# Latent projection of a hybrid mixer: rotated position columns in the queries' product, paired nope keys, eight banks

## The diff under test

The q weights gain 32 columns per head and slice: the rope columns, swapped by halves and with the sign of the rotation. One product of 128 rows then holds q and its rotated part, and VectorE forms the rope rows from the bank (three operations, two of them with the bank as an input, the last with both). The nope keys of two heads come from one product of 128 rows, so k has 4 units; ScalarE copies the two halves apart. All eight banks go round. The rotation of the key stays a matmul and moves with its three VectorE operations ahead of the transposes and splits. Angles and their sines are formed on 64 partitions. The weights of k are loaded in four pieces of 64 columns per head. The splits of k's and v's weights move to units 2 and 4 on ScalarE and heads 3 and 5 on VectorE. The squares begin at index 10 and not 9, and the root stays at index 19, which is now the last of 20 units. The attention's small tiles move to another place in SBUF.

```diff
@@ -2886,7 +2886,7 @@
     C2 = round((two_pi - C1) * 2 ** 21) / 2 ** 21
     C3 = two_pi - C1 - C2
     MAGIC = 1.5 * 2 ** 23
-    R = slice(NOPE, QKD)
+    ANGLES_OF = slice(NOPE, P)
 
     SILU, ANGLES, DT, DT_EXP, DT_SUM, DT_LN, SINES, DT_END = CB + 2, CB + 3, CB + 2, CB + 5, CB + 7, CB + 7, CB + 10, CB + 9
     CONSTS = CB + 6
@@ -2921,8 +2921,9 @@
             pool.dma_start(conv_b[:, :], dram["conv_b_2"]).then_inc(loads, 16)
             pool.dma_start(heads[:, 0:2], dram["ssd_heads"]).then_inc(loads, 16)
             pool.dma_start(keep[:, :], dram["chunk_keep2"]).then_inc(loads, 16)
-            pool.dma_start(pos_i[R, :], dram["positions_2"].broadcast_to([ROPE, T])).then_inc(loads, 16)
-            pool.dma_start(inv[R, :], dram["rope_inv"]).then_inc(loads, 16)
+            pool.dma_start(pos_i[ANGLES_OF, :], dram["positions_2"].broadcast_to([2 * ROPE, T])).then_inc(loads, 16)
+            for at in (NOPE, QKD):
+                pool.dma_start(inv[at:at + ROPE, :], dram["rope_inv"]).then_inc(loads, 16)
             pool.dma_start(mask, dram["causal_t"]).then_inc(m.consts, 16)
             pool.dma_start(m.d_skip[:, :], dram["d_skip_2"].broadcast_to([P, SH])).then_inc(m.consts, 16)
             pool.wait_ge(rows_clear, 2)
...
@@ -3028,8 +3029,8 @@
             act.activation(soft[:, 3, :], soft[:, 1, :], ACT.Ln).then_inc(exp_stage, 1)
         if n == SINES:
             act.wait_ge(ang_ready, 1)
-            act.activation(m.sin[R, :], pos[R, :], ACT.Sin)
-            act.activation(m.cos[R, :], folded[R, :], ACT.Sin)
+            act.activation(m.sin[ANGLES_OF, :], pos[ANGLES_OF, :], ACT.Sin)
+            act.activation(m.cos[ANGLES_OF, :], folded[ANGLES_OF, :], ACT.Sin)
 
     project(core, feat, weights, moves, beside, beside_dve, before_moves, beside_act)
 
@@ -3189,7 +3190,7 @@
     G = HPG * SHD
     with ExitStack() as ctx:
         state = room.sbuf("ssd_state", [P, 2, SG, G])
-        carried = room.sbuf("carried", [P, D])
+        carried = m.cb[:, :, :, :].rearrange("p g c s -> p (g c s)")
         y_bank = [psum(nc, ctx, f"y_bank{i}", [P, D]) for i in range(2)]
         c_bank = psum(nc, ctx, "carry_bank", [P, D])
         s_bank = psum(nc, ctx, "state_bank", [P, D])
@@ -3200,7 +3201,7 @@
 
         @block.sync
         def _(sp):
-            sp.dma_start(a.w_q[:, :, :], dram["w_uq_2"]).then_inc(a.loads, 16)
+            sp.dma_start(a.w_q[:, :, :].rearrange("p (h k) c -> p h (k c)", h=MH), dram["w_uq_2"]).then_inc(a.loads, 16)
             sp.dma_start(a.lat_norm[:, :], dram["latent_norm"]).then_inc(a.loads, 16)
             sp.dma_start(a.turn[NOPE:QKD, :], dram["rope_turn2"]).then_inc(a.loads, 16)
 
@@ -3254,7 +3255,9 @@
                 act.activation(m.z[:, tile, :], m.z[:, tile, :], ACT.Silu)
             act.wait_ge(a.loads, 48)
             act.wait_ge(m.skipped, 1)
-            act.activation(a.w_q_high[:, :, :], a.w_q[:, :, :], ACT.Copy).then_inc(a.w_q_split, 1)
+            act.activation(a.w_q_high[:, :, 0:QKD], a.w_q[:, :, :], ACT.Copy).then_inc(a.w_q_split, 1)
+            for to, source, sign in ROPE_SWAP:
+                act.activation(a.w_q_high[:, :, to], a.w_q[:, :, source], ACT.Copy, scale=sign).then_inc(a.w_q_split, 1)
 
         @block.vector
         def _(dve):
@@ -3312,15 +3315,23 @@
             add_carried(2)
             add_diagonal(3)
             add_carried(3)
-            dve.wait_ge(a.w_q_split, 1)
-            dve.tensor_tensor(a.w_q_low[:, :, :], a.w_q[:, :, :], a.w_q_high[:, :, :].bitcast(F32), ALU.subtract)
+            dve.wait_ge(a.w_q_split, 1 + len(ROPE_SWAP))
+            dve.tensor_tensor(a.w_q_low[:, :, 0:QKD], a.w_q[:, :, :], a.w_q_high[:, :, 0:QKD].bitcast(F32), ALU.subtract)
+            for to, source, sign in ROPE_SWAP:
+                dve.scalar_tensor_tensor(a.w_q_low[:, :, to], a.w_q[:, :, source], sign, a.w_q_high[:, :, to].bitcast(F32),
+                                         ALU.mult, ALU.subtract)
+
+
+ROPE_SWAP = ((slice(QKD, QKD + ROPE // 2), slice(NOPE + ROPE // 2, QKD), -1.0),
+             (slice(QKD + ROPE // 2, P), slice(NOPE, NOPE + ROPE // 2), 1.0))
 
 
 def mla_projection(core, t, dram, m, a):
 
     nc = core.nc
     QK3, KV2 = QL // P, KVL // P
-    R = slice(NOPE, QKD)
+    ROPES, SWAPPED = slice(NOPE, QKD), slice(QKD, P)
+    BANKS = 8
     with ExitStack() as ctx:
         w_q, lat_norm, turn = (a.w_q_high, a.w_q_low), a.lat_norm, a.turn
 
@@ -3330,11 +3341,10 @@
             raw = sbuf(nc, ctx, name, shape)
             return raw, sbuf(nc, ctx, f"{name}_high", shape, F32R), Scratch(nc, at).sbuf(f"{name}_low", shape, F32R)
 
-        w_k_raw, *w_k = halves("w_k", [P, MH, KV2 * NOPE])
+        w_k_raw, *w_k = halves("w_k", [P, MH // 2, KVL])
         w_v_raw, *w_v = halves("w_v", [P, 2, KV2, BANK])
         lat = Parts(core, ctx, "lat_t", [P, QK3 + KV2, T])
-        swung = sbuf(nc, ctx, "swung2", [P, 2, T])
-        bank = [psum(nc, ctx, f"mla_bank{i}", [P, BANK]) for i in range(8)]
+        bank = [psum(nc, ctx, f"mla_bank{i}", [P, BANK]) for i in range(BANKS)]
         k_in, v_in, turned, high, low, split_high, split_low, projected, proj_moved = [
             core.sem(f"mla_{n}") for n in ("k_in", "v_in", "turned", "high", "low", "split_high", "split_low", "projected",
                                            "proj_moved")]
@@ -3343,16 +3353,19 @@
         H = D // SG
         sq = m.z[:, 0, 0:H]
         ss = m.ss[:, :, 0:SG]
-        SQUARES, ROOTS = MH + 1, MH + SG * TT + 3
+        SQUARES, ROOTS = MH + 2, MH + SG * TT + 3
         block = ctx.enter_context(nc.Block())
         NB = QK3 + KV2
 
-        units = [("q", h, 0) for h in range(MH)] + [("k", h, 0) for h in range(MH)] + \
+        units = [("q", h, 0) for h in range(MH)] + [("k", pair, 0) for pair in range(MH // 2)] + \
                 [("v", tile, c) for tile in range(TT) for c in range(2)]
 
         @block.sync
         def _(sp):
-            sp.dma_start(w_k_raw[:, :, :], dram["w_uk"]).then_inc(k_in, 16)
+            for k in range(KV2):
+                for odd in range(2):
+                    at = k * P + odd * NOPE
+                    sp.dma_start(w_k_raw[:, :, at:at + NOPE], dram["w_uk"][:, odd::2, k * NOPE:(k + 1) * NOPE]).then_inc(k_in, 16)
             sp.dma_start(w_v_raw[:, :, :, :], dram["w_uv"]).then_inc(v_in, 16)
 
         @block.scalar
@@ -3361,10 +3374,11 @@
             for f in range(NB):
                 act.wait_ge(turned, f + 1)
                 act.activation(lat.high[:, f, :], bank[f][:, :], ACT.Copy, scale=lat_norm[:, f:f + 1]).then_inc(high, 1)
-            act.wait_ge(k_in, 16)
-            act.activation(w_k[0][:, :, :], w_k_raw[:, :, :], ACT.Copy).then_inc(split_high, 1)
             for u, (kind, i, c) in enumerate(units):
-                if u == 3:
+                if u == 2:
+                    act.wait_ge(k_in, 32 * KV2)
+                    act.activation(w_k[0][:, :, :], w_k_raw[:, :, :], ACT.Copy).then_inc(split_high, 1)
+                if u == 4:
                     act.wait_ge(v_in, 16)
                     act.activation(w_v[0][:, :, :, :], w_v_raw[:, :, :, :], ACT.Copy).then_inc(split_high, 1)
                 act.wait_ge(projected, u + 1)
@@ -3378,36 +3392,43 @@
                 if u == ROOTS:
                     act.wait_ge(mean_ready, 1)
                     act.activation(ss, ss, ACT.Sqrt).then_inc(m.root_ready, 1)
+                own = bank[u % BANKS]
                 if kind == "q":
-                    act.activation(a.q[:, i, :], bank[u % 5][0:QKD, :], ACT.Copy).then_inc(proj_moved, 1)
+                    act.activation(a.q[0:NOPE, i, :], own[0:NOPE, :], ACT.Copy).then_inc(proj_moved, 1)
                 elif kind == "k":
-                    act.activation(a.k[0:NOPE, i, :], bank[u % 5][0:NOPE, :], ACT.Copy).then_inc(proj_moved, 1)
+                    act.activation(a.k[0:NOPE, 2 * i, :], own[0:NOPE, :], ACT.Copy)
+                    act.activation(a.k[0:NOPE, 2 * i + 1, :], own[NOPE:P, :], ACT.Copy).then_inc(proj_moved, 1)
                 else:
-                    act.activation(a.v[:, i, c * BANK:(c + 1) * BANK], bank[u % 5][:, :], ACT.Copy).then_inc(proj_moved, 1)
+                    act.activation(a.v[:, i, c * BANK:(c + 1) * BANK], own[:, :], ACT.Copy).then_inc(proj_moved, 1)
 
         @block.vector
         def _(dve):
             chain = core.chain(dve, "dve_step")
             link = chain.link
+            dve.wait_ge(rot_done, 1)
+            link(dve.tensor_tensor(bank[BANKS - 1][ROPES, :], bank[BANKS - 1][ROPES, :], m.sin[ROPES, :], ALU.mult))
+            link(dve.tensor_tensor(m.k_rope[ROPES, :], m.k_rope[ROPES, :], m.cos[ROPES, :], ALU.mult))
+            dve.tensor_tensor(m.k_rope[ROPES, :], m.k_rope[ROPES, :], bank[BANKS - 1][ROPES, :], ALU.add).then_inc(rotated, 1)
             dve.wait_ge(a.loads, 48)
             for f in range(NB):
                 dve.wait_ge(high, f + 1)
                 dve.scalar_tensor_tensor(lat.low[:, f, :], bank[f][:, :], lat_norm[:, f:f + 1],
```

(96 more changed lines are left out.)

## What the kernel has to compute

```python
q = (rmsnorm_2(cq, q_norm_w) @ w_uq).reshape(b, S, MLA_HEADS, QK_DIM)      # 8 heads of 96
q_nope, q_rope = jnp.split(q, [QK_NOPE], axis=-1)                          # 64 and 32
kv = (rmsnorm_2(ckv, kv_norm_w) @ w_ukv).reshape(b, S, MLA_HEADS, QK_NOPE + V_HEAD)
k_nope, v = jnp.split(kv, [QK_NOPE], axis=-1)                              # 64 and 128
q_rope = apply_rope_2(q_rope, cos[:, :, None], sin[:, :, None])
k_rope = apply_rope_2(k_rope_raw, cos, sin)                                # one for all heads
attn = mla_causal_attention(q_nope, q_rope, k_nope, k_rope, v)

def apply_rope_2(u, cos, sin):
    u1, u2 = jnp.split(u, 2, axis=-1)
    return jnp.concatenate([u1 * cos - u2 * sin, u2 * cos + u1 * sin], axis=-1)
```

## The kernel as it stood

| | |
|---|---|
| median of 3 executions | 2883.14 us (2881.48 to 2883.98) |
| profiled execution: time / span | 2880.48 us / 2878.7 us |
| PE busy, share of the span | 2607.5 us, 91% |
| DVE / ACT / POOL busy | 1846.9 / 1279.4 / 695.4 us |
| mean granted TensorE clock | 0.983 |
| latent projection: first transpose to first score matmul | 2277.45 to 2335.21 us of the span |

### Its profile

How to read it: one execution, slowest core, us unless ns; L and a number is a source line. 1 busy time by engine, 2 the same in 40 slices (tenths; PEclk the granted TensorE clock), 3 DMA queues, 4 the chain that set the end, 5 groups by cost and what they waited for, 6 DMA issues and landing times. The chain is left out here.

```text
span 2878.7 us, 32591 instructions
## 1 busy us (share of the span) xinstructions
PE 2607.5 (91%) x11490; PEld 1781.8 (62%) x11490; DVE 1846.9 (64%) x3805; ACT 1279.4 (44%) x2855; POOL 695.4 (24%) x662
## 2 busy tenths in 40 slices
PE   8998987979889777799999999899999998999998
PEld 8886683434445232355555555499788566788887
DVE  7787467776777677777777776655664765432323
ACT  3244235444444444555557555444335454232222
POOL 3210003434444444444443444200000210000000
PEclk9998999999999999999999999999999999999999
DMA  7853048999999999999999999756231103123322
GB/s 280 282 165 114 23 169 318 417 410 417 421 420 405 421 411 421 419 417 419 417 407 409 418 415 417 295 184 212 90 97 48 39 24 103 52 92 99 102 96 73
DMA packets 131539, 751.04 MB, mean 261 GB/s; under 512 B 17264, under 2 KB 17680, under 8 KB 65040
## 3 DMA queue, kind: packets, MB, share of 16 engines
q0 software_dynamic: 82336, 575.94, 49.5%
q1 hardware_dynamic: 49040, 173.02, 17.3%
HBM read 746.70 MB, written 2.10 MB: 260 GB/s over the span
## 5 line engine op out<-in xcount | busy, mean ns | idle before, releaser
L1855 PE MATMUL peer_y<-rows,diag 128*128 128x512 f32 x2048 | 995.3, 613 | 166.5 <-ACT diag L1835 157.8
L1809 DVE CUSTOM_DVE_ANT_0 rows<-rows,hidden 128x1024 f32<-128x1024 f32 x512 | 627.5, 1226 | 354.6 <-DMA rows<-in_peer_table,experts 351.8
L1796 POOL DMA_INDIRECT rows<-in_peer_table,experts x512 | 593.1, 1158 | 983.7 <-PE peer_y L1855 763.7
L1855 PEld LDWEIGHTS peer_y<-rows,diag 128*128 128x128 f32 x2048 | 363.7, 192 | 579.6 <-issue 287.8
L1832 ACT ACTIVATE hid<-hid 128x1 f32<-128x1 f32 x512 | 102.6, 200 | 532.5 <-DVE hid L1809 528.5
L2469 DVE TENSOR_TENSOR piece_w_low<-piece_raw,piece_w_high 128x1024 fp32r<-128x1024 f32 x132 | 161.3, 1222 | 96.7 <-ACT piece_w_high L2464 96.5
L1835 ACT ACTIVATE diag<-ident,hid 128x128 f32<-128x128 f32 x512 | 205.6, 402 | 16.7
L2464 ACT ACTIVATE piece_w_high<-piece_raw 128x1024 fp32r<-128x1024 f32 x132 | 138.8, 1052 | 104.6 <-PE out_bank L152 77.6
L1833 ACT ACTIVATE hid<-hid,gates 128x1 f32<-128x1 f32 x512 | 150.8, 295 | 16.6
L150 PE MATMUL peer_y<-peer_feat_high,early_w_high 128*128 128x256 f32 x352 | 144.0, 409 | 1.4 <-issue 1.4
L411 ACT ACTIVATE proj_w_high<-proj_raw 128x1024 fp32r<-128x1024 f32 (+2 forms) x57 | 57.6, 1013 | 191.2 <-PE proj_pair L152 98.9
(11 more groups left out here) (624 smaller groups left out, 5542.1 us busy)
## 6 DMA issues: line engine op xcount, KB each, us to landing
ada<-in_w_ada POOLq DMA_DIRECT2D x96, 384.0 KB, 4.9
piece_raw<-in_ffn_w_gate SPq DMA_DIRECT2D x44, 512.0 KB, 3.5
piece_raw<-in_ffn_w_up SPq DMA_DIRECT2D x44, 512.0 KB, 4.5
piece_raw<-in_ffn_w_down SPq DMA_DIRECT2D x44, 512.0 KB, 3.5
query_raw<-in_peer_w_query SPq DMA_DIRECT2D x32, 512.0 KB, 7.3
early_raw<-in_ffn_w_gate SPq DMA_DIRECT2D x22, 512.0 KB, 8.0
early_raw<-in_ffn_w_up SPq DMA_DIRECT2D x22, 512.0 KB, 7.8
early_raw<-in_ffn_w_down SPq DMA_DIRECT2D x22, 512.0 KB, 7.8
```

Of the source, the lines that this page charges most:

```text
L1796: pool.indirect_dma_start(self.rows[:, b, :], None, self.table, bass.IndirectOffsetOnAxis(ap=self.experts[:, unit % self.SETS, n % TOPK:n ...
L1809: dve.tensor_tensor_reduce(out=self.rows[:, b, 0:D], in0=self.rows[:, b, 0:D], in1=self.hidden[:, tile, :], scale=1.0, scalar=0.0, op0=ALU ...
L1855: last = pe.matmul(self.y[self.bank(tile)][:, c * BANK:(c + 1) * BANK], self.diag[:, b, :], self.rows[:, b, D + c * BANK:D + (c + 1) * BAN ...
```

## Timing with the edit

Change in run time: -0.52%.

The changed kernel takes 2869.3 us (median of 5, 2865.65 to 2871.57) against 2883.62 us before (2881.48 to 2885.86): a ratio of 0.9948 with a 95% interval of 0.9937 to 0.9959, or 14.3 us less. Its profiled execution took 2870.56 us, with a span of 2868.7 us.

What follows compares the result with a forecast made beforehand. TensorE was taken to set the pace where the change acts: -19.8 (products) + 2.6 (key's rotation) + 1.0 (weight split) + 1.5 (root) gave -14.7 us. The forecast was 2868.5 us, range 2861 to 2875 us.

Steps and rivals of the forecast that it cites:

- Matmul counts at a pitch of 0.23 us: In the q, k and v products, 72, 24 and 48 matmuls remain: 33.2 us, 19.8 us less.
- The clock in the k stretch: In the k stretch before, the granted clock fell to 0.81 after waits for banks; rotations and waits for copies lie there.
- The key's rotation first: Ahead of the latents' split, the key's three VectorE operations and its matmul add about 2.6 us.
- The wider weight split: At the end of the stage before, 768 more elements in the query weights' split add about 1.0 us.
- The root behind the last product: The root, with its table load of 1.28 us, falls behind the last product: 1.5 us more with its waits.
- VectorE and eight banks: VectorE needs about 2.1 us per head, operations reading a bank at 0.69 us; eight banks take up the two splits.
- Later stages keep the gain: Stages after the products start earlier, aren't bound by loads, and were expected to keep the 14.7 us.
- The strongest way to the other side: k weights land late, ScalarE holds all banks, clock falls; over 15 us lost, about 2889 us; slower: chance 0.03.

## Looking back

### Why the prediction was right, and where its steps missed

The prediction said 2868.5 us, 14.7 us less; measured were 2869.3 us, 14.3 us less. The mechanism was right: the pace of TensorE's own instructions set the stage, and fewer of them shortened it. That the total came out to within a microsecond is partly luck: two costs that were set too high, by 0.9 us each, cancel most of two of 1.3 us that were left out.

**The main cause** is that the eight query rotations left TensorE. With nothing but those eight matmuls taken out of the old kernel (VectorE's work kept, the rotated queries replaced by other data, and so neither engine waiting for the other over them), the stage went from 57.76 to 43.46 us and the kernel from 2883.4 to 2870.5 us. Each rotation is a float32 matmul of 32 rows that holds TensorE for about as long as five of the 128-row matmuls around it: the q stretch went from 23.8 to 16.8 us when its six were gone, 1.17 us each, with 0.2 us of waits for VectorE among them. The Trainium skill, in "FP8 and Floating Point Precision", section "TensorE Precision Notes", says that true float32 takes four passes through the array; the trace fits, with 0.97 us from a rotation's start to the next matmul's, against 0.23 us per matmul of reduced-precision parts. In the k stretch two more rotations, a wait of 1.82 us for VectorE and a half clock behind it made 18.3 us of what took 11.0 us without them. VectorE was late there because its two operations on SBUF had taken 5.0 us for one head beside GpSimd, where they take 1.35 us alone, and because the split of the v weights, 2.29 us, stood ahead of the operation that the rotation waited for.

**Matmul counts at a pitch of 0.23 us** (said: 33.2 us for q, k and v, 19.8 us less). k took 5.44 us for 5.5 and v 11.0 for 11.1. With the keys put back to one head per product the k stretch grew by 5.60 us, and the kernel took 2873.6 us, 4.3 us more. The q products took 18.06 us for 16.6: the granted clock was at half (matmuls 0.43 us apart, 1.2 GHz for 2.4) from about 2288.8 to 2292 us. That was not foreseen, and it is the step that missed by most: the sum priced q at full clock throughout. In four variants of the changed kernel, in which the low clock fell on the stretch ahead of them, the q products took 16.45 to 16.49 us, so the low clock cost 1.6 us in the q products of the changed kernel. The three products fell by 18.5 us, not 19.8.

**The clock in the k stretch** (said: it fell after waits for the rotations' banks). With the rotations gone from the old kernel the wait and the half clock went too. The waits for ScalarE's copies, which the prediction also put there, are not in the trace: TensorE was busy for 16.28 of 18.10 us and idle for the 1.82 us of the wait for VectorE. A wait alone doesn't always bring the fall: with only the keys paired in the old kernel, a rotation among the q products waited 1.99 us and the clock there stayed at 1.00. The changed kernel has a fall of its own, near the stage's start: in the five profiles with its longer weight split (its own and four variants) TensorE stood idle for 2.4 us before the stage's first matmul, and the clock was at half in the head (the key's rotation and the transposes, up to the first q product) or in the first q products; in the three profiles with the old split the idle time was 1.2 to 1.5 us, and none had it. Moving the key's rotation behind the splits took away a later pause of 2.0 us and didn't stop the fall. That the longer idle time in front of the stage is its cause is the best reading, but no run changed it alone, so the cause stays open.

**The key's rotation first** (said: 2.6 us more). The first q product started 5.35 us after the stage's first matmul and not 3.66: 1.7 us, oversized by 0.9. The price of 2.6 us took the matmul and VectorE's three operations as all added; but VectorE began the latents' splits 1.54 us after the stage's first matmul before, having waited 1.92 us for their input, and 3.22 us after it now, so part of the rotation runs in that wait. Put back behind the splits, the stage took 39.5 us for 41.5 and the kernel 2866.3 us (2869.3 us as changed, with intervals that overlap); 1.7 us of the stage's 2.0 us are the order, and the rest is that the low clock fell on the transposes, where it cost less.

**The wider weight split** (said: 1.0 us). Two operations took 1.02 us behind the old one of 2.56 us. Right.

**The root behind the last product** (said: 1.5 us). From the first v product to the first score matmul it was 12.63 us for 12.00: 0.6 us, set too high by 0.9. The table load of 1.28 us began 0.7 us before the last product ended, so only the rest of it, with the root, held back the last copy. With one head per product in the keys, where the root comes before the last product, the same stretch took 11.98 us.

**VectorE and eight banks** (said: 2.1 us per head, not stretched, and the splits absorbed). The three operations took 0.69, 0.71 and 0.69 us while GpSimd worked, where the two with both inputs in SBUF had taken up to 2.8 us before; the 1.1 us of the prediction is the mean of one of these two, which took from 0.67 to 2.4 us. The Trainium skill, in "SBUF — State Buffer", section "Who interferes with whom", says that an operation of VectorE with two SBUF inputs contends with a GpSimd instruction that reads SBUF, and one with at most one such input, outside the two-port modes, doesn't; this trace agrees. The split of the k weights, two SBUF inputs, took 2.77 us for 1.23 and was indeed absorbed: behind the head, TensorE waited for VectorE nowhere in the stage. With five banks the k stretch waited 1.8 us more and the kernel took 2872.6 us, so the banks are a small part.

**Later stages keep the gain** (said: all of it). They kept all but 1.3 us: attention took 57.2 us for 56.5, and the output projection 104.7 for 104.1, with a mean granted clock of 0.95 for 0.98. This is one profile of each kernel, and no run shows that the change is the cause.

The ledger: -18.5 (products) + 1.7 (head) + 0.6 (tail) is -16.2 in the stage, + 1.0 (weight split) + 1.3 (later) gives -13.9 us, against -14.3 us timed. The two profiled executions differ by 9.9 us only, since the changed kernel's was 4 us late before anything that the change touches. The strongest way to the other side, k weights that land late in small pieces, did not occur: ScalarE split them at 2294.30 us, right behind its second copy, with no wait for the load.

By parts, timed: the rotated columns alone (five banks, one head per key product) brought 7.8 us, less than the 13.0 us of dropping the rotations, since they pay for the wider split, the key's rotation ahead, the low clock at the stage's start and the waits for banks; with eight banks it was 9.9 us, and with the pairs as well 14.3 us; the pairs alone in the old kernel brought 1.9 us, not separable from nothing. So pairing is worth 4.3 us once the rotations are gone and was not shown to be worth anything with them in place; why a stage that was 7.4 us shorter in the profile gave so little in time stays open.

### What to carry to other kernels

A small true-float32 matmul between products of reduced-precision parts cost as much as five full ones here, and where it reads a result of its own stream it also ties TensorE to the copying and the elementwise engines; a fixed linear map of a product's output was cheaper as extra weight columns: q products of 128 rows kept the 0.23 us per matmul of those of 96. Look at the pitch across such a matmul, not at its share of busy time: eight of them here were 9 us of own time and 5 us of waits and low clock. When TensorE stands idle for other work ahead of a stage, allow for a stretch at half clock behind the idle time as well: here it came in all five profiles with 2.4 us of idle time and cost 0.2 to 1.6 us, though its cause was not shown.

### What the runs showed of the hardware

- A float32 matmul of 32 by 32 weights and 512 columns cost TensorE 1.17 us in the stream (7.0 us for six, with 0.2 us of waits), where 128 by 128 reduced-precision ones cost 0.23 us.
- An operation of VectorE from PSUM to PSUM, 32x512, shifted by 32 partitions, took 0.71 us, against 0.69 us for PSUM to SBUF; neither was stretched beside GpSimd, while operations with both inputs in SBUF went from 0.68 to 2.8 us.
- A wait of TensorE doesn't settle whether the clock falls: behind one of 1.82 us in the k stretch of the old kernel it was at half for 6.8 us, and behind one of 1.99 us, in the q products of the old kernel with only its keys paired, it stayed at full.
- Where the low clock falls decides what it costs: in the changed kernel with one head per key product it fell on the head, which took 5.59 us at a mean clock of 0.69 for 5.35 us at full clock, since TensorE waits for the other engines there; on the q products of the changed kernel the same kind of fall cost 1.6 us.
